# Differential attention in units of a whole head instead of one head and one token tile

## The edit

A unit becomes a head with both token tiles, with 384 columns for each half: the second tile's 256 keys first, then the first tile's 128. The units number 16 instead of 32. In the first three groups a unit starts every six chunks, with transposes at the fifth chunk after its scores and outputs at the sixth; in the last group every four, with three and four. All four score matmuls of a unit are issued together, half 0 into bank 6 and half 1 into bank 7, in every group; the separate placement and order of the last group's scores are dropped. The probabilities have one buffer in place of two. They are computed two chunks after the scores are asked for instead of one; the chunks of the block transposes move, and the norm of a group's outputs is applied at chunk 1 instead of 2.

```diff
@@ -92,10 +92,14 @@
 
 
 CROSS_UNITS = [(2 * pair, t) for t in range(TOK) for pair in range(MEM_HEADS // 2)]
-DIFF_UNITS = [(h, t) for h in range(HEADS) for t in (1, 0)]
-GROUP_UNITS = len(DIFF_UNITS) // QT
-TAIL_FIRST = (QT - 1) * GROUP_UNITS
-FIRST_UNIT = {"cross 0": 0, "diff": len(CROSS_UNITS), "cross 1": len(CROSS_UNITS) + len(DIFF_UNITS)}
+
+
+DIFF_PARTS = ((1, 0, 2 * P), (0, 2 * P, P))
+DIFF_WIDTH = 3 * P
+DIFF_TILES = ((1, 0), (1, 1), (0, 0))
+GROUP_UNITS = HPB
+FIRST_UNIT = {"cross 0": 0, "diff": len(CROSS_UNITS), "cross 1": len(CROSS_UNITS) + HEADS}
+DIFF_HOOKS = (3, 6, 4)
 
 
 def unit_steps(at, count, every, transpose_at, output_at):
@@ -108,12 +112,12 @@
 
 def diff_steps(at):
 
-    return unit_steps(at, GROUP_UNITS, 3, 2, 3)
+    return unit_steps(at, GROUP_UNITS, 6, 5, 6)
 
 
 def tail_steps(at):
 
-    return unit_steps(at, GROUP_UNITS, 2, 2, 3)
+    return unit_steps(at, GROUP_UNITS, 4, 3, 4)
 
 
 def cross_steps(at):
...
@@ -242,6 +246,7 @@
         oT_lo = aT_lo[:, 0:OT, :]
         oT_hi = aT_hi[:, FT - OT:FT, :]
         xqT = (xq_a, xq_b)
+        e_diff = e_buf[:, :, :, :].rearrange("p u c k -> p (u c k)")[:, 0:2 * DIFF_WIDTH].rearrange("p (i k) -> p i k", i=2)
 
         mem_T = ((aT_hi[:, 0:KT, :], aT_lo[:, OT:OT + KT, :]),
                  (aT_hi[:, FT - OT:FT - OT + KT, :], aT_lo[:, 0:KT, :]))
...
@@ -326,11 +330,8 @@
 
             return bank[banks + b][:, :].rearrange("p (a q) -> p a q", a=2)
 
-        def score_place(n, i):
-
-            if n >= TAIL_FIRST:
-                return bank[S_BANK][:, i * SEQ:(i + 1) * SEQ]
-            return bank[(S_BANK, AT_BANK)[i]][:, i * SEQ:(i + 1) * SEQ]
+        def score_place(i):
+            return bank[(S_BANK, AT_BANK)[i]]
 
         def col(row):
             return cols[:, row:row + 1]
...
@@ -361,7 +362,7 @@
                 return (lambda c: cross_step(IN_CHUNKS * (b - 2 - layer) + c)) if cross_step else None, 5
             if layer == 0 and b >= 4:
                 group, third = divmod(b - 4, 3)
-                return (lambda c: diff_step(group, IN_CHUNKS * third + c)), HOOK + third
+                return (lambda c: diff_step(group, IN_CHUNKS * third + c)), DIFF_HOOKS[third]
             return None, HOOK
 
         def outputs_due(layer, b):
...
@@ -590,14 +591,6 @@
                 if tr is not None:
                     cross_transpose(layer, tr)
 
-            def diff_score(n, i):
-                h, t = DIFF_UNITS[n]
-                group = h // HPB
-                part = slice(i * QK, (i + 1) * QK)
-                return nc.tensor.matmul(score_place(n, i)[:, 0:(t + 1) * P],
-                                        qT[part, group % 2, h % HPB, t * P:(t + 1) * P],
-                                        kT[part, group % 2, h % HPB, 0:(t + 1) * P], start=True, stop=True)
-
             def diff_scores(n):
 
 
@@ -605,46 +598,38 @@
                 wait(pe, T_free, tally.at("t"))
                 wait(pe, s_free, n)
                 pe.wait_ge(at_copied, FIRST_UNIT["diff"] + n)
-                diff_score(n, 0)
-                diff_score(n, 1).then_inc(s_done, 1)
+                group = n // HPB
+                for t, first, keys in DIFF_PARTS:
+                    for i in range(2):
+                        part = slice(i * QK, (i + 1) * QK)
+                        last = nc.tensor.matmul(score_place(i)[:, first:first + keys],
+                                                qT[part, group % 2, n % HPB, t * P:(t + 1) * P],
+                                                kT[part, group % 2, n % HPB, 0:keys], start=True, stop=True)
+                last.then_inc(s_done, 1)
                 asked["diff_scores"] = n + 1
 
-            def tail_scores(n, i):
-
-
-                if i == 0:
-                    wait(pe, T_free, tally.at("t"))
-                    wait(pe, s_free, n)
-                    diff_score(n, 0).then_inc(s_half, 1)
-                else:
-                    pe.wait_ge(s_half, n + 1 - TAIL_FIRST)
-                    diff_score(n, 1).then_inc(s_done, 1)
-                asked["diff_scores"] = n + 1
-
             def diff_transpose(n):
-                h, t = DIFF_UNITS[n]
                 u = FIRST_UNIT["diff"] + n
                 pe.wait_ge(probs, n + 1)
                 wait(pe, T_free, tally.at("t"))
                 wait(pe, at_copied, u)
-                for m in range(t + 1):
-                    last = nc.tensor.transpose(bank[AT_BANK][:, m * P:(m + 1) * P],
-                                               e_buf[:, u % 2, 0, m * P:(m + 1) * P], ident[:, :])
+                for k in range(len(DIFF_TILES)):
+                    last = nc.tensor.transpose(bank[AT_BANK][:, k * P:(k + 1) * P],
+                                               e_diff[:, 0, k * P:(k + 1) * P], ident[:, :])
                 last.then_inc(at_done, 1)
                 asked["transposed"] = u + 1
 
             def diff_output(n):
-                h, t = DIFF_UNITS[n]
                 u = FIRST_UNIT["diff"] + n
-                group = h // HPB
-                if n % GROUP_UNITS == 0:
+                group, place = divmod(n, HPB)
+                if place == 0:
 
                     pe.wait_ge(y_ready, outputs_in_y[0])
                 pe.wait_ge(at_copied, u + 1)
-                for m in range(t + 1):
-                    last = nc.tensor.matmul(bank[O_BANKS + t][:, (h % HPB) * HD:(h % HPB + 1) * HD],
-                                            at_T[:, u % 2, m * P:(m + 1) * P],
-                                            v_a[:, group % 2, m, (h % HPB) * HD:(h % HPB + 1) * HD],
+                for k, (t, m) in enumerate(DIFF_TILES):
+                    last = nc.tensor.matmul(bank[O_BANKS + t][:, place * HD:(place + 1) * HD],
+                                            at_T[:, u % 2, k * P:(k + 1) * P],
+                                            v_a[:, group % 2, m, place * HD:(place + 1) * HD],
                                             start=(m == 0), stop=(m == t))
                 last.then_inc(o_done, 1)
 
@@ -654,9 +639,6 @@
 
                 s, tr, o = steps_of(at)
                 first = group * GROUP_UNITS
-                tail = group == QT - 1
-                if tail and s is not None:
-                    tail_scores(first + s, 0)
                 if at == 0:
                     outputs_in_y[0] = tally.at("y", 1)
                     if group > 0:
@@ -666,10 +648,7 @@
                 if o is not None:
                     diff_output(first + o)
                 if s is not None:
-                    if tail:
-                        tail_scores(first + s, 1)
-                    else:
-                        diff_scores(first + s)
+                    diff_scores(first + s)
 
             stream_T = (hT_hi, hT_lo)
             hidden_T = (aT_hi, aT_lo)
...
@@ -725,10 +704,9 @@
                                     after(*p)
                             product(mixer_T, bases[b], c, OUT_ORDER, c == 0, False, (0, OUT_EARLY - 2))
                     diff_step(QT - 1, 2 * OUT_EARLY, tail_steps)
-                    diff_step(QT - 1, 2 * OUT_EARLY + 1, tail_steps)
-
-
-                    wait(pe, s_free, len(DIFF_UNITS))
+
+
+                    wait(pe, s_free, HEADS)
                     t_banks[0] = O_BANKS
                     bases += (T_BANKS,)
                     for i, (b, c) in enumerate(END_CHUNKS):
...
@@ -938,18 +916,16 @@
             def diff_step(group, at, steps_of=diff_steps):
                 s, tr, _ = steps_of(at)
                 if tr is not None:
-                    n = group * GROUP_UNITS + tr
-                    copy_T(FIRST_UNIT["diff"] + n, (DIFF_UNITS[n][1] + 1) * P)
+                    copy_T(FIRST_UNIT["diff"] + group * GROUP_UNITS + tr, DIFF_WIDTH)
                 if s is not None:
-                    n = group * GROUP_UNITS + s
-                    h, t = DIFF_UNITS[n]
-                    u = FIRST_UNIT["diff"] + n
-                    e, st = e_buf[:, u % 2], stat[:, u % 2]
+                    u = FIRST_UNIT["diff"] + group * GROUP_UNITS + s
+                    st = stat[:, u % 2]
                     act.wait_ge(max_done, u + 1)
-                    for i in range(2):
-
-                        last = nc.scalar.activation(e[:, i, 0:(t + 1) * P], e[:, i, 0:(t + 1) * P], ACT.Exp,
-                                                    bias=st[:, 2 + i:3 + i], scale=-1.0, accum_out=st[:, 4 + i:5 + i])
+                    for t, first, keys in DIFF_PARTS:
+                        for i in range(2):
+                            e = e_diff[:, i, first:first + keys]
+                            last = nc.scalar.activation(e, e, ACT.Exp, bias=st[:, 2 * t + i:2 * t + i + 1], scale=-1.0,
+                                                        accum_out=st[:, 4 + 2 * t + i:5 + 2 * t + i])
                     last.then_inc(exp_done, 1)
 
 
...
@@ -1311,7 +1286,7 @@
                     for kind, j in previous:
                         if c == 0:
```

(51 more changed lines are left out.)

## The computation

```python
q, k, v = jnp.split(p, [H * 2 * dq, 2 * H * 2 * dq], axis=-1)      # H = 16, dq = 64, dv = 128
q = rms_norm(q.reshape(B_, S_, H, 2, dq), q_g) * dq ** -0.5
k = rms_norm(k.reshape(B_, S_, H, 2, dq), k_g)
...
s = jnp.einsum('ibhqd,ibhkd->ibhqk', qb, k).astype(f32) + bias      # i: the two halves
s = jnp.where(allowed, s, -jnp.inf)                                 # chunk-causal, chunks of 64
pr = jax.nn.softmax(s, axis=-1)
attn = pr[0] - lam * pr[1]
return jnp.einsum('bhqk,bhkd->bhqd', attn, v)
...
o = rms_norm(o, subln_g) * (1.0 - lambda_init)
```

## The kernel as it stood

| | |
|---|---|
| time, median of 3 runs | 2444.86 us (2444.85 to 2446.34) |
| the profiled execution | 2445.82 us, span 2444.0 us |
| TensorE matmuls busy | 2422.9 us, 99% of the span |
| VectorE busy | 1264.3 us, 52% |
| ScalarE busy | 1090.5 us, 45% |
| granted TensorE clock | 1.00 throughout |
| share of TensorE in the chain that ended last | 97% |
| score matmuls (L597), first and last start | 219.7 and 517.5 us |
| TensorE busy in 285 to 351 us | 64.63 of 66.00 us |
| TensorE busy in 483 to 530 us | 46.08 of 47.00 us |
| first outputs (L645) waiting for y (VectorE, L1155) | 1.3 us, in 2 waits |
| last transpose (L631) to the outputs behind it (L645), start to start | 0.64 us (523.87 to 524.51), 0.37 us of it idle |
| VectorE reciprocal (L1365) waiting for the exponentials (L951) | 24.7 us, in 24 waits |

### Its profile

How to read it: one execution, slowest core, us unless ns; L and a number is a source line. 1 busy time by engine, 2 the same in 40 slices (tenths; PEclk the granted TensorE clock), 3 DMA queues, 4 the chain that set the end, 5 groups by cost and what they waited for, 6 DMA issues and landing times.

```text
span 2444.0 us, 28866 instructions
## 1 busy us (share of the span) xinstructions
PE 2422.9 (99%) x10818; PEld 1949.8 (80%) x10818; DVE 1264.3 (52%) x1513; ACT 1090.5 (45%) x1407; POOL 48.1 (2%) x60
## 2 busy tenths in 40 slices
PE   8999999999999999999999999999999999999999
PEld 6877777778888888888888888888888888888887
DVE  5555666655445445444444546655444444444443
ACT  6644555545434444443444454444444444443332
POOL 1000110000000000000000000000000000000000
PEclk9999999999999999999999999999999999999999
DMA  7565555445666666665566755555666666666664
GB/s 249 184 190 149 161 155 155 147 149 179 181 188 182 182 185 185 183 182 186 184 187 183 232 163 164 177 176 181 183 187 181 186 183 181 187 183 186 197 196 142
DMA packets 229577, 440.81 MB, mean 180 GB/s; under 512 B 14573, under 2 KB 16754, under 8 KB 229234
## 3 DMA queue, kind: packets, MB, share of 16 engines
q1 hardware_dynamic: 223186, 430.01, 59.0%
q10 hardware_dynamic: 6304, 9.61, 1.1%
HBM read 437.45 MB, written 2.12 MB: 180 GB/s over the span
## 4 chain that ended last, share of the span: by engine, by line
PE 97%; DVE 1%; ACT 1%; issue 0%; ACTq 0%; DMA 0%; POOL 0%; DVEq 0%
PE bank L461 31%; PE bank L459 31%; PE bank L460 31%; PE bank L479 2%; PE bank L597 1%; PE bank L645 0%; ACT w_hi L774 0%; PE bank L525 0%; PE bank L578 0%; DVE aT_lo L1183 0%; PE bank L631 0%; ACT aT_hi L811 0%; DVE w_lo L1115 0%; DVE y L1155 0%; ACTq L1059 0%
## 5 line engine op out<-in xcount | busy, mean ns | idle before, releaser
L1115 DVE TENSOR_TENSOR w_lo<-raw,w_hi 128x1024 fp32r<-128x1024 f32 x816 | 997.8, 1225 | 1116.3 <-ACT w_hi L774 1115.1
L774 ACT ACTIVATE w_hi<-raw 128x1024 fp32r<-128x1024 f32 x816 | 862.7, 1059 | 1229.9 <-PE bank L461 1225.3
L461 PE MATMUL bank<-w_hi,hT_lo 128*128 128x512 f32 x2112 | 841.2, 398 | 0.0
L459 PE MATMUL bank<-w_hi,hT_hi 128*128 128x512 f32 x2112 | 840.5, 398 | 0.0
L460 PE MATMUL bank<-w_lo,hT_hi 128*128 128x512 f32 x2112 | 832.5, 394 | 0.0
L460 PEld LDWEIGHTS bank<-w_lo,hT_hi 128*128 128x128 f32 x2112 | 396.8, 188 | 96.9
L459 PEld LDWEIGHTS bank<-w_hi,hT_hi 128*128 128x128 f32 x2112 | 396.7, 188 | 96.0 <-issue 4.0
L461 PEld LDWEIGHTS bank<-w_hi,hT_lo 128*128 128x128 f32 x2112 | 396.5, 188 | 92.3
L461 PE MATMUL bank<-w_hi,aT_lo 128*128 128x512 f32 x1152 | 459.3, 399 | 0.0
L459 PE MATMUL bank<-w_hi,aT_hi 128*128 128x512 f32 x1152 | 457.1, 397 | 0.8 <-DVE aT_lo L1183 0.8
L460 PE MATMUL bank<-w_lo,aT_hi 128*128 128x512 f32 x1152 | 455.0, 395 | 0.0
(11 more groups left out here) (96 smaller groups left out, 611.8 us busy)
## 6 DMA issues: line engine op xcount, KB each, us to landing
raw<-in_ffn_w_gate_dram SPq DMA_DIRECT2D x176, 512.0 KB, 3.6
raw<-in_ffn_w_up_dram SPq DMA_DIRECT2D x176, 512.0 KB, 3.6
raw<-in_ffn_w_down_dram SPq DMA_DIRECT2D x176, 512.0 KB, 4.0
raw<-in_a_w_in_dram SPq DMA_DIRECT2D x104, 512.0 KB, 3.7
raw<-in_b_w_in_dram SPq DMA_DIRECT2D x72, 512.0 KB, 3.7
raw<-in_a_w_out_dram SPq DMA_DIRECT2D x40, 512.0 KB, 3.9
raw<-in_b_w_out_dram SPq DMA_DIRECT2D x40, 512.0 KB, 4.1
raw<-in_mem_w_kv_dram SPq DMA_DIRECT2D x32, 512.0 KB, 4.5
```

Of the source, the lines that this page charges most:

```text
L459: nc.tensor.matmul(o, hi[:, k, rows], w_hi[:, slot, a, :], start=(first and a == 0), stop=False)
L461: last = nc.tensor.matmul(o, lo[:, k, rows], w_hi[:, slot, a, :], start=False, stop=(last_one and a == CHUNK_KT - 1))
L774: nc.scalar.activation(w_hi[:, slot], raw[:, slot], ACT.Copy).then_inc(hi_ready, 1)
L1115: nc.vector.tensor_tensor(w_lo[:, slot], raw[:, slot], w_hi[:, slot].bitcast(F32), ALU.subtract).then_inc(chunk_split, 1)
```

## Expected

The prediction took TensorE to bound the differential attention (219 to 525 us). Scores 4.2, returns 3.0 and waits 2.0, less 0.7 given back, sum to 8.5 us saved: 2436.4 us, range 2432.5 to 2440.5.

## Timing with the edit

Faster: a run takes 0.58% less time than it did.

The changed kernel takes 2430.99 us (median of 5 runs, 2429.97 to 2431.79) against 2444.86 us before: 13.9 us less, a ratio of 0.9942 with a 95% interval of 0.9929 to 0.9955. The profiled execution has a span of 2429.2 us (before 2444.0, from an execution 1.0 us above the median), at a granted clock of 1.00 throughout.

The account below looks back on a forecast made before the run.

Parts of the forecast that it names:

- the two largest terms: In the differential attention: 4.2 us saved by the last group's score halves, 3.0 us by fewer returns to projection matmuls.
- TensorE bounds this stretch, so only its time counts: Differential attention, 219 to 525 us: TensorE is busy nearly throughout, so only its time counts.
- The last group's halves, put side by side, save 4.2 us: Last group's scores: two banks and adjacent halves save 0.62 + 0.42 = 1.04 us for each of four heads.
- The number and the shapes of the small matmuls stay; their order and what they wait for change: Differential attention's small matmuls: same number and shapes; the score saving from order was 4.2 us, last group only.
- Returns to the projection stream halve and save 3.0 us: First projection matmul after small work takes 0.33 us, not 0.23; returns fall from about 64 to 32, 0.095 us each.
- Waits worth 2 us go: TensorE waits in the differential attention: transposes later behind the scores remove some 2 us in three places.
- The waits of a group's first outputs for y: First outputs wait 1.3 us for y; most of that should go.
- The wait behind the last transposes (0.5 us): After the last transpose: about 0.5 us of waiting should go.
- The 0.55 us wait for the transposed outputs of the third group: Wait before the last group's score at 486.58 us: 0.55 us, should go.
- 0.7 us given back in the last group by probabilities behind the norm: Allowance of 0.7 us: last group's norm precedes first head's probabilities on VectorE; four bias passes precede a transpose.
- The strongest way to slower, about 2 us of waiting at each head through the one buffer: Sixteen heads: single e buffer and longer scores-to-probabilities chain cost some 32 us less the 8.5, about 2468 us; slower: 0.03.

## Review

### Why the prediction was too small

Forecast were 2436.4 us, 8.5 us less; measured were 2430.99 us, 13.9 us less, below the range of 2432.5 to 2440.5. The direction and the two largest terms held; the sum put at nothing a saving of 3.2 us in the score matmuls and 2.0 us around the small matmuls, and the waits were mis-sized.

The main cause of the measured gain is TensorE time in and around the score matmuls, which use 64 rows of the array. From start to start they took 20.99 us in 40 unbroken stretches ("runs") before and 13.64 us in 16 after, 7.35 us less for the same matmuls. Two experiments show that the order of these matmuls sets their price. With a head's two token tiles put apart in the changed kernel, and all else kept, it lost 4.3 us. With the two halves put apart in 15 of the 16 heads, it took 2444.77 us against 2445.68 us of the kernel before, timed together, and 13 us were gone. (This second order is harsher than that of before, where only the last group had its halves apart, so the 13 us are not the share of the order in the gain; that share is the 7.35 us and what lies at the edges of the runs.)

- *TensorE bounds this stretch, so only its time counts*: right. VectorE was at 52% and ScalarE at 45%, before and after, and TensorE time showed up in the total: with the token tiles apart, 5.15 us more between the same two matmuls lengthened the profiled span by 5.1 us.
- *The last group's halves, put side by side, save 4.2 us*: right as far as it went. With the halves put apart, one half of a head alone took 0.85 us, as long as both halves together, so neighbours overlap entirely. A head of the last group took 2.09 us in four runs (0.42 + 0.42 + 0.62 + 0.63); two pairs take 1.05 us; four heads save 4.2 us.
- *What failed: "The number and the shapes of the small matmuls stay; their order and what they wait for change", priced for scores in the last group only.* In every group the two token tiles' pairs now stand in one run, and a run of 64-row matmuls has a price of its own. Both pairs took 0.85 us, not 0.63 + 0.42 = 1.05 us: 0.20 us for each of 16 heads, 3.2 us, which the sum lacked. With 4.2 us this gives 7.4 of the measured 7.35 us. The run shows also at its neighbours: with the pairs apart, and the number of matmuls the same, each extra run cost 0.40 us (0.20 in the scores, 0.09 ahead of them, 0.11 in the outputs between), and the kernel lost 4.3 us. Splitting the outputs instead, which adds a run of full-height matmuls, cost nothing (2431.02 us). So what costs is the change between 64-row and 128-row matmuls. There the weight load waits: 0.37 us into scores behind a projection matmul, 0.33 us out of a 256-key pair, and 0.12 to 0.13 us into scores behind the outputs or out of a 128-key pair. The rows that the pair was priced by held this cost already: 0.63 us for 256 keys and 0.42 us for 128 are not in the ratio of two to one. An estimate from these two, 0.21 us for the run and 0.21 us for each 128 keys, gives 0.84 us for both pairs in one run; 0.85 was measured. The Trainium skill ("TensorEngine Tiling (Array Packing)", section Key Properties) says that changing the tiling mode drains the engine and that different tiles work in parallel. The trace agrees with the second by the 0.85 us for one half or two; with the first as far as it shows, by the loads' waits of 0.37 and 0.33 us, since it doesn't show a drain itself.
- *Returns to the projection stream halve and save 3.0 us*: right, 2.85 us (63 returns to 33).
- *Waits worth 2 us go*: mis-sized. The forecast was 2.0 us less and 0.7 us new, 1.3 us net; by the starts, waits of 5.03 us were there and 2.61 us were left, 2.42 us net. The waits of a group's first outputs for y, the earlier outputs after their norm, went as forecast. The norm at chunk 1, put alone into the kernel before, took them away and shortened the stretch by 2.2 us; but in the changed kernel these outputs also stand at a later chunk, at least 4.9 us behind y, so the longer unit may do it as well, and the two were not separated. The wait behind the last transposes (0.5 us) went too. Not counted were two waits of 0.90 and 0.87 us in which transposes of the attention stood one chunk behind a block's transposes; in the new schedule the transposes come two or three chunks behind, and these waits are gone. The 0.55 us wait for the transposed outputs of the third group, which "should go", did not: it moved to a projection matmul and grew to 1.64 us, where ScalarE now has four exponentials in front of that copy (read from the trace; no run tests it).
- *0.7 us given back in the last group by probabilities behind the norm*: right in kind, 0.65 us idle at the first head's transposes; the growth of the wait just named came on top.
- *The strongest way to slower, about 2 us of waiting at each head through the one buffer*: did not happen. One wait of 0.65 us for probabilities is all in sixteen heads.

Counted together: 7.35 for scores, 2.85 for returns, 2.42 for waits, and 2.0 for outputs, transposes and the edges ahead of score runs, 14.6 us by the traces' starts, where the medians differ by 13.9. Of the 2.0 us, 0.8 stood ahead of eight score runs directly behind projection matmuls; now outputs stand ahead of all but the first. Another 0.3, in the outputs, went with the waits for y; it went too when the norm alone was moved. The other 0.9, in outputs and transposes, was not separated.

### What to carry to other kernels

Count the places where TensorE goes from full-height matmuls to matmuls on half of its rows and back, not only the matmuls: put all such work of a step side by side, with the halves alternating (here each half had its own bank; no run tried one bank for neighbours). Price such a run by two sizes of it; if the longer isn't longer in proportion, the rest is a cost per run, and merging runs can save it. When a unit of interleaved work grows, look at what stands behind it in ScalarE's and VectorE's order: here a block's copy one chunk later stood behind the whole larger unit.

### What the runs showed of the hardware

A run of 64-row float32 matmuls between full-height ones cost 0.40 us besides the part that grows with the keys. Only 0.20 us of it lie in the run itself; 0.11 us show up in the full-height products between two such runs (0.87 instead of 0.76 us) and 0.09 us in the last projection matmul ahead (0.33 instead of 0.24 us). The page shows none of this as idle TensorE: these places count as busy, and only the starts and the weight loads' waits, for which the profile names no releaser ("issue"), give it away. Two halves on rows 0 to 63 and 64 to 127, side by side, took 0.85 us together, and one half alone took as long.
